# Two tiles' inverse levels side by side, and a wider spread of a slot's steps, in a gated DeltaNet and attention layer

### Which function is being tuned?

```python
h = rms_norm(x, norm1_w[l]) * (1.0 + scale1) + shift1
proj = h @ w_in[l]
...
qkv = jax.nn.silu(causal_depthwise_conv(jnp.concatenate([gq, gk, gv], axis=-1), conv_w[l]))
...
G = jnp.cumsum(g, axis=-1)
decay = jnp.exp(jnp.where(causal, G[..., :, None] - G[..., None, :], -jnp.inf))
A = jnp.where(strict, jnp.einsum('bhncd,bhnsd->bhncs', kb, k) * decay, 0.0)
L = A + jnp.eye(CHUNK, dtype=A.dtype)
sol = lax.linalg.triangular_solve(L, rhs, left_side=True, lower=True, unit_diagonal=True)
...
def step(S, inp):
    u_c, w_c, qk_c, qd_c, kd_c, dec_c = inp
    v_new = u_c - jnp.einsum('bhcd,bhde->bhce', w_c, S)
    o = jnp.einsum('bhcd,bhde->bhce', qd_c, S) + jnp.einsum('bhcs,bhse->bhce', qk_c, v_new)
    S = S * dec_c[..., None, None] + jnp.einsum('bhcd,bhce->bhde', kd_c, v_new)
    return S, o
...
mixed = jnp.concatenate([o_g, o_s], axis=-1) @ w_out[l]
x = x + gate1 * mixed
h2 = rms_norm(x, norm2_w[l]) * (1.0 + scale2) + shift2
ffn = (jax.nn.silu(h2 @ w_gate[l]) * (h2 @ w_up[l])) @ w_down[l]
x = x + gate2 * ffn
```

### What was edited?

The levels of one tile's inverse are spread over two slots: slot n has p1 of levels 1 to 3 and p2 of levels 1 and 2 of tile n, and p1 of levels 4 and 5 and p2 of levels 3 to 5 of tile n-1. The steps whose matmuls have 64 rows stand together at five positions of a slot (`group`): in each, one level step of each of the two tiles, a step of the recurrence, and kvT, KK, QK, T0 or oT. The recurrence now works on tile n-2 and the output norm on tile n-3, so the list has one slot more. The steps sw1 to sw5 have fixed positions, sm4 and sm5 stand later, the norm steps nq and nr of two tiles stand in the odd slot, and soT moves to the next slot. T and W get buffers of their own (three and four), MT three, QKm four, kdv two instead of three, and rr and vn one instead of two; lines that only follow from that are left out.

```diff
@@ -50,12 +51,18 @@
 
     late = lambda a, b: a if odd else b
 
+    def group(k, i):
+        return 0.03 + 0.2 * k + 0.001 * i
+
+
     t = n + 5
     if 0 <= t < NTILE:
-        add(0.05, "nq", t)
-        add(late(0.15, 0.62), "nr", t)
-        add(late(0.2, 0.66), "nx", t)
-        add(late(0.3, 0.72), "nT", t)
+        if odd:
+            for i in range(2):
+                add(0.05 + 0.3 * i, "nq", t + i)
+                add(0.12 + 0.3 * i, "nr", t + i)
+        add(late(0.18, 0.02), "nx", t)
+        add(late(0.3, 0.16), "nT", t)
     p = (n + 3) // 2 if odd else (n + 2) // 2
     full = p >= 8
     if 0 <= p < NPAIR:
@@ -63,71 +70,81 @@
             ccs = list(range(12)) if full else list(range(4, 12))
             add(0.0, "halo", p)
             for i, cc in enumerate(ccs):
-                add(0.02 + 0.9 * i / len(ccs), "pj", p, cc)
+                add(0.01 + 0.95 * i / len(ccs), "pj", p, cc)
             if p == 7:
-                add(0.9, "pq", p)
+                add(0.97, "pq", p)
         else:
             ccs = list(range(4, 8)) + (list(range(4)) if full else []) + list(range(8, 12))
             for i, cc in enumerate(ccs):
-                add(0.4 * i / len(ccs), "cv", p, cc)
+                add(0.1 + 0.36 * i / len(ccs), "cv", p, cc)
             if full:
                 for j in range(4):
-                    add(0.4 + 0.03 * j, "z", p, j)
-            add(0.4 * (len(ccs) - 3) / len(ccs), "sq", p)
-            add(0.53, "ab", p)
+                    add(0.46 + 0.02 * j, "z", p, j)
+            add(0.1 + 0.36 * (len(ccs) - 3) / len(ccs), "sq", p)
+            add(0.5, "ab", p)
             add(0.56, "sm1", p)
             add(0.6, "sm2", p)
             add(0.66, "sm3", p)
-            add(0.74, "sm4", p)
-            add(0.8, "sm5", p)
+            add(0.9, "sm4", p)
+            add(0.93, "sm5", p)
     t = n + 1
     if 0 <= t < NTILE:
-        add(late(0.0, 0.45), "Z", t)
-        add(late(0.12, 0.5), "kvT", t)
-        add(late(0.2, 0.6), "E", t)
-        add(late(0.32, 0.68), "KK", t)
+        add(late(0.1, 0.4), "Z", t)
+        add(late(0.28, 0.55), "E", t)
+        add(group(late(2, 3), 4), "KK", t)
         if t >= 16:
-            add(late(0.4, 0.74), "QK", t)
-        add(late(0.5, 0.78), "W0", t)
-        add(late(0.7, 0.9), "T0", t)
+            add(group(late(2, 3), 5), "QK", t)
+        add(late(0.5, 0.7), "W0", t)
+        add(group(late(3, 4), 5), "T0", t)
     t = n
     if 0 <= t < NTILE:
-        for lv in range(1, 6):
-            add(0.03 + 0.19 * (lv - 1), "p1", t, lv)
-            add(0.125 + 0.19 * (lv - 1), "p2", t, lv)
+        for lv in range(1, 4):
+            add(group(2 * lv - 2, 0), "p1", t, lv)
+        for lv in range(1, 3):
+            add(group(2 * lv - 1, 0), "p2", t, lv)
     t = n - 1
     if 0 <= t < NTILE:
+        add(group(late(1, 2), 3), "kvT", t)
+        add(group(1, 1), "p1", t, 4)
+        add(group(3, 1), "p1", t, 5)
+        for lv in range(3, 6):
+            add(group(2 * lv - 6, 1), "p2", t, lv)
+    t = n - 2
+    if 0 <= t < NTILE:
         for c in range(2):
-            add(0.04 + 0.46 * c, "kS", t, c)
-            add(0.18 + 0.46 * c, "Wr", t, c)
-            add(0.32 + 0.46 * c, "dS", t, c)
+            add(group(3 * c, 2), "kS", t, c)
+            add(group(1 + 3 * c, 2), "Wr", t, c)
+            add(0.95 if c else group(2, 2), "dS", t, c)
             if t >= 16:
-                add(0.36 + 0.46 * c, "o2", t, c)
+                add(0.955 if c else group(2, 2.5), "o2", t, c)
         if t == 15:
-            add(0.9, "flip")
-    t = n - 2
+            add(0.96, "flip")
+    t = n - 3
     if 16 <= t < NTILE:
-        add(0.06, "osq", t)
-        add(0.12, "ored", t)
-        add(late(0.2, 0.6), "ro", t)
-        add(late(0.28, 0.66), "on", t)
-        add(late(0.4, 0.74), "oT", t)
+        add(0.015, "osq", t)
+        add(0.04, "ored", t)
+        add(0.09, "ro", t)
+        add(0.14, "on", t)
+        add(group(1, 4), "oT", t)
     t = n + 3
     if 15 <= t < NTILE:
         b = t - 16
-        sw = [("sw1", b), ("sw2", b), ("sw3", b), ("sw4", b), ("sw5", b)]
+        for pos, step in zip((0.04, 0.1, 0.14, 0.2, 0.38) if odd else (0.26, 0.34, 0.57, 0.61, 0.72), ("sw1", "sw2", "sw3", "sw4", "sw5")):
+            add(pos, step, b)
         if b >= 0:
             for kvh in range(2):
-                sw += [("sc", b, kvh, 0), ("sc", b, kvh, 1), ("pv", b, kvh)]
-            sw.append(("soT", b))
-        for i, s in enumerate(sw):
-            add(late(0.08, 0.55) + late(0.85, 0.42) * i / len(sw), *s)
+                for kb in range(2):
+                    add(late(0.42, 0.76) + late(0.2, 0.1) * kvh + 0.04 * kb, "sc", b, kvh, kb)
+                add(late(0.56, 0.84) + late(0.22, 0.1) * kvh, "pv", b, kvh)
+    t = n + 2
+    if 16 <= t < NTILE:
+        add(0.05, "soT", t - 16)
     return [s for _, _, s in sorted(out)]
 
 
 def phase_a_steps():
     out = []
-    for n in range(-5, NTILE + 2):
+    for n in range(-5, NTILE + 3):
         out += slot_steps(n)
     for t in range(18):
         b = [("wo", t), ("bq", t)] if t < 16 else []
@@ -347,14 +364,15 @@
                 ("scal", 32, F32), ("lhi", 16, BF16), ("llo", 16, BF16))} for i in range(3)]
         Z = alloc(sA, [128, 512])
         DT = alloc(sA, [128, 512], BF16)
-        MT = [alloc(sA, [128, 512], BF16) for i in range(2)]
+        MT = [alloc(sA, [128, 512], BF16) for i in range(3)]
         Q = [None] + [alloc(sA, [128, 512], BF16) for i in range(5)]
-        TW = [alloc(sA, [128, 1024], BF16) for i in range(3)]
-        kdv = [alloc(sA, [128, 1024], BF16) for i in range(3)]
-        QKm = [alloc(sA, [128, 512], BF16) for i in range(3)]
+        Ts = [alloc(sA, [128, 512], BF16) for i in range(3)]
+        Ws = [alloc(sA, [128, 512], BF16) for i in range(4)]
+        kdv = [alloc(sA, [128, 1024], BF16) for i in range(2)]
+        QKm = [alloc(sA, [128, 512], BF16) for i in range(4)]
         tS = alloc(sA, [128, 512])
-        rr = [alloc(sA, [128, 256], BF16) for i in range(2)]
-        vn = [alloc(sA, [128, 256], BF16) for i in range(2)]
+        rr = alloc(sA, [128, 256], BF16)
+        vn = alloc(sA, [128, 256], BF16)
         S = alloc(sA, [128, 256])
         Sdec = alloc(sA, [128, 256])
         Sb = alloc(sA, [128, 256], BF16)
@@ -432,12 +450,12 @@
         def packed(ap, lv):
             return ap.rearrange("p (k b) -> p k b", b=BS[lv])
 
-        def tw_cols(tw, R, lv):
+        def tw_cols(t, lv):
+
             b = BS[lv]
-            nk = 512 // (2 * b)
-            base = tw[R, 0:1]
+            base, other = Ts[t % 3][:, 0:1], Ws[t % 4][:, 0:1]
             pstep = list(base.ap)[0]
-            return bass.AP(tensor=base.tensor, offset=base.offset, ap=[pstep, [512 + b, 2], [2 * b, nk], [1, b]])
+            return bass.AP(tensor=base.tensor, offset=base.offset, ap=[pstep, [other.offset - base.offset + b, 2], [2 * b, 256 // b], [1, b]])
@@ -722,17 +740,17 @@
                     lv = s[2]
                     pt, _, filled = fill(s)
                     bank_read(("T0", n) if lv == 1 else ("p2", n, lv - 1))
-                    T = TW[n % 3][:, 0:512]
+                    T = Ts[n % 3]
                     for k in range(8):
                         hs = slice(k * 64, (k + 1) * 64)
                         for R in PAR:
-                            ins = mm(packed(pt[R, k * 32:(k + 1) * 32], lv), MT[n % 2][R, hs], even(T[R, hs], lv), True, True)
+                            ins = mm(packed(pt[R, k * 32:(k + 1) * 32], lv), MT[n % 3][R, hs], even(T[R, hs], lv), True, True)
                     ins.then_inc(filled, 1)
...
@@ -934,6 +952,8 @@
                     act(cs3[n % 3][:, s[2], :], pt[:, 0:256], AF.Silu).then_inc(freed, 1)
                 elif st == "z":
                     pt, _, freed = have(s)
+                    if n >= 11 and s[2] == 0:
+                        bank_read(("oT", 2 * n - 5))
                     act(zs3[n % 3][:, s[2], :], pt[:, 0:256], AF.Silu).then_inc(freed, 1)
                 elif st == "ab":
                     kk = 96 if n >= 8 else 64
...
```

More of the change, by code:

```diff
@@ L714, in pe_program @@
                     e.wait_ge(s_W0, 2 * rank[("W0", n)] + 2)
-                    W = TW[n % 3][:, 512:1024]
+                    W = Ws[n % 4]
                     for k in range(8):
@@ L762, in pe_program @@
                     e.wait_ge(s_r, rank[("kS", n, c)] + 1)
-                    W = TW[n % 3][:, 512:1024]
-                    r = rr[rank[("kS", n, c)] % 2]
+                    W = Ws[n % 4]
+                    r = rr
                     for pr in range(4):
@@ L773, in pe_program @@
                     bank_read(("Wr", n, c))
-                    v = vn[rank[("Wr", n, c)] % 2]
+                    v = vn
                     if st == "o2":
                         bank_read(("QK", n))
-                    lhs = kdv[n % 3] if st == "dS" else QKm[n % 3]
+                    lhs = kdv[n % 2] if st == "dS" else QKm[n % 4]
```

(20 more changed lines are left out.)

### What does the profiler show before the change?

How to read it: one execution, slowest core, us unless ns; L and a number is a source line. 1 busy time by engine, 2 the same in 40 slices (tenths; PEclk the granted TensorE clock), 3 DMA queues, 4 the chain that set the end, 5 groups by cost and what they waited for, 6 DMA issues and landing times.

```text
span 1654.4 us, 46717 instructions; the slowest of 8 cores (1636.0 to 1654.4 us)
## 1 busy us (share of the span) xinstructions
PE 1396.5 (84%) x18345; PEld 842.3 (51%) x18345; DVE 752.3 (45%) x1623; ACT 592.2 (36%) x1477; POOL 100.2 (6%) x125
## 2 busy tenths in 40 slices
PE   2567878888888898988889896687899999999998
PEld 0345555666655565656556564543434444444443
DVE  4125555665644455555555566666412212212212
ACT  1443444455555454555555442135411010110110
POOL 3111000000000000000000005200341000000000
PEclk9978799898988797979788796589899999999999
DMA  9995321000000000000000008535998200101101
GB/s 166 178 150 91 62 65 35 29 28 29 28 15 15 15 15 15 16 27 11 19 15 2 2 3 162 133 122 184 180 126 82 99 1 35 68 1 64 39 1 77
DMA packets 86961, 99.50 MB, mean 60 GB/s; under 512 B 51552, under 2 KB 67168, under 8 KB 86752
## 3 DMA queue, kind: packets, MB, share of 16 engines
q0 software_dynamic: 67344, 36.37, 18.7%
q1 hardware_dynamic: 19408, 60.13, 10.9%
HBM read 115.03 MB, written 17.83 MB: 80 GB/s over the span
## 4 chain that ended last, share of the span: by engine, by line
PE 66%; ACT 10%; DMA 10%; DVE 7%; issue 6%; POOL 0%; DVEq 0%; ACTq 0%; SPq 0%; POOLq 0%
PE ps L873 14%; PE ps L644 10%; PE ps L883 9%; DMA arena<-w_gate 6%; PE ps L660 5%; ACT arena L923 4%; PE ps L729 3%; PE ps L745 3%; DMA arena<-w_ada 2%; PE ps L843 2%; PE ps L743 2%; PE ps L802 2%; DMA arena<-b_ada_b 2%; PE ps L700 1%; PE ps L583 1%
## 5 line engine op out<-in xcount | busy, mean ns | idle before, releaser
L873 PE MATMUL ps<-arena 128*128 128x512 bf16 x1408 | 307.7, 380 | 7.4 <-DMA arena<-w_gate 6.6
L644 PE MATMUL ps<-arena 128*128 128x256 bf16 x1536 | 216.8, 291 | 16.4 <-ACT arena L923 8.6
L873 PEld LDWEIGHTS ps<-arena 128*128 128x128 bf16 x1408 | 136.8, 98 | 177.6 <-issue 16.7
L1028 ACT ACTIVATE arena<-ps 128x512 f32<-128x512 f32 x88 | 52.5, 597 | 370.5 <-PE ps L873 370.4
L1313 DVE TENSOR_TENSOR arena<-arena,ps 128x512 bf16<-128x512 f32 x88 | 60.5, 688 | 251.5 <-PE ps L873 247.4
L644 PEld LDWEIGHTS ps<-arena 128*128 128x128 bf16 x1536 | 145.8, 103 | 55.1 <-issue 28.9
L883 PE MATMUL ps<-arena 128*128 128x512 bf16 x704 | 152.6, 379 | 0.0
L1194 DVE TENSOR_TENSOR arena<-arena,ps 128x512 bf16<-128x512 bf16 x128 | 87.5, 684 | 74.4 <-PE ps L745 74.4
L928 ACT ACTIVATE arena<-ps 128x256 bf16<-128x256 f32 x160 | 62.3, 389 | 155.5 <-PE ps L644 147.5
L660 PE MATMUL ps<-arena 128*128 128x256 bf16 x640 | 97.7, 285 | 23.3 <-ACT arena L934 19.8
L745 PE MATMUL ps<-arena 64*64 64x32 bf16 x2560 | 106.1, 187 | 12.9 <-DVE arena L1185 12.1
(11 more groups left out here) (174 smaller groups left out, 1909.6 us busy)
## 6 DMA issues: line engine op xcount, KB each, us to landing
arena<-xo SPq DMA_DIRECT2D x32, 512.0 KB, 3.8
arena<-w_ada POOLq DMA_DIRECT2D x12, 1024.0 KB, 19.9
arena<-xp SPq DMA_DIRECT2D x16, 512.0 KB, 7.2
x_rows<-arena SPq DMA_DIRECT2D x16, 512.0 KB, 3.4
arena<-x_rows SPq DMA_DIRECT2D x16, 512.0 KB, 3.2
y<-arena SPq DMA_DIRECT2D x16, 512.0 KB, 2.6
arena<-w_down POOLq DMA_DIRECT2D x22, 256.0 KB, 23.5
arena<-w_gate POOLq DMA_DIRECT2D x22, 256.0 KB, 16.3
```

The lines of the kernel that those rows point to most:

```text
L644: ins = mm(pt[:, 0:256], win3[:, kc, c0:c0 + 128], hT3[n % 2][:, kc, :], kc == 0, kc == 7)
L873: ins = e.matmul(pt[:, :], lhsT=blocks[k][:, kc, :], rhs=h2T3[:, kc, t0:t0 + 512], start=kc == 0, stop=kc == 7)
```

### How fast was the old version?

| before | value |
|---|---|
| time, median of 3 runs | 1688.27 us (1662.83 to 1715.02) |
| the profiled execution, its own time | 1655.9 us |
| its span on the slowest core | 1654.4 us |
| TensorE matmul busy, whole span | 1396.5 us (84%) |
| TensorE busy, VectorE busy, ScalarE busy, 420 to 620 us | 172.9, 104.2, 106.0 us |
| TensorE busy, 820 to 950 us | 112.0 of 130 us, granted clock 0.86 |
| TensorE busy, 950 to 1050 us | 79.4 of 100 us, granted clock 0.77 |
| TensorE busy, 1200 to 1655 us (FFN) | 442.8 of 455 us, granted clock 1.00 |
| idle of TensorE before the level steps, 50 to 950 us | L729 13.7, L743 12.4, L745 7.8 us |
| idle before projection (L644) and convolution (L660), 50 to 950 us | 16.2 and 22.0 us |

### What did the forecast say?

TensorE was taken to bound the mixer. The sum was 1655.9 - 43 - 25 - 27 + 20 + 10 = 1591 us, predicted as 1590 us, with 1535 to 1650 us to hold it 8 times in 10.

### What happened to the run time?

New time over old: 1.077, so slower.

The changed kernel takes 1790.1 us (median of 4 runs, 1786.3 to 1793.9), and the ratio to the kernel before is 1.077, with a 95% interval of 1.073 to 1.082: 7.7% slower. Some executions of all these kernels are disturbed by a lower clock on one die; they are left out of this ratio and of all that follow, and out of the times given for the experiments, so the kernel before counts as 1661 to 1664 us.

What follows compares the result with a forecast made beforehand.

Steps and rivals of the forecast that it cites:

- TensorE bounds the mixer: Between 420 and 620 us TensorE is busy 172.9 of 200 us, while VectorE has 104 and ScalarE 106.
- The waits of sw5, sm4 and soT go (43 us): Own-tile stretch: other work placed between sw4 and sw5, sm3 and sm4, pv and soT saves some 43 us.
- The waits before the level steps of the inverse go (25 us): Other-half stretch: a second tile's level between p1 and p2 takes about 25 us of 33.9 us idle time.
- The clock comes back (27 us): If TensorE's long waits go, a third of the clock's missing tenth over 800 us returns, some 27 us.
- New waits (10 us): Projection and convolution keeping two banks, single rr and vn, and bunched VectorE passes add about 10 us.
- Grouping saves at turns between shapes (counted as nothing): Grouping the 64-row steps may save a little at each turn between shapes; nothing was counted for it.
- The longer end (20 us): One more slot at the end, with granted clock 0.77 and little other work left, adds about 20 us.
- The strongest other side (1700 us: VectorE overrun by the groups): Groups overrun VectorE, 32 slots each gain two 1.5 us waits, clock stays 0.89; near 1700 us; over 2% slower: 0.09.

### Why was the prediction wrong?

The forecast was 1590 us, the time is 1790 us. The main cause, outright: TensorE now runs through its steps on the two shared PSUM banks (projection, convolution, nT, attention) one right after the other, because the 64-row steps, which have banks of their own and used to stand between them, were bunched into five groups. Many shared steps then wait for ScalarE or VectorE to empty a bank, mostly in short waits, and the time at the lower clock grows with them. Most of the loss lies in the own-tile stretch, from the start of sm1 for the eighth pair of tiles to that for the last pair: it took 581.2 us before and takes 676.8 us. With nothing changed in the changed kernel but the distance within the groups (0.035 of a slot instead of 0.001, with W0 and T0, two steps that prepare the next tile, a little later to suit), the kernel took 1738 us instead of 1790 us and this stretch 622.6 us. With the other steps at their old positions, the same edit made the stretch 621.5 us instead of 653.3 us.

- **TensorE bounds the mixer.** Right: ScalarE and VectorE work as much as before, and the stretch grew by 95.6 us, of which 65.4 us are new idle time of TensorE.
- **The waits of sw5, sm4 and soT go (43 us).** Half right. The new positions alone, put into the kernel before, brought the gaps of 1.2 us and more from 47.3 to 32.8 us. In the changed kernel the waits of sm4 and soT are all but gone between 420 and 820 us, but sw5 waits 19.0 us there instead of 19.8: less for its input, more for its bank. One of the three was misread: sm4 was taken to stand behind sm3, but its 11.4 us ended with ScalarE's pass that empties nT's bank (around 638.5 us in the trace before), while sm3's output stood ready from 633.7 us. It was a wait for a shared bank, the very kind that the change makes more of.
- **The waits before the level steps of the inverse go (25 us).** Right in itself, and even more: idle time before the level groups fell from 54.4 to 13.5 us over the run. But before projection and convolution it rose from 39.7 to 90.9 us, and the stretch of the other half's tiles, where the gain was looked for, became 12.1 us longer (334.4 to 346.5 us). What filled the gaps of the inverse had until then filled the gaps of the shared banks.
- **The clock comes back (27 us).** Wrong in sign. It fell from 0.89 to 0.82 between 420 and 620 us; in the own-tile stretch the time at its lower level, 1.2 GHz, rose from 146.9 to 255.9 us. TensorE's busy time in the stretch, with 8734 matmuls instead of 8781, grew by 30.2 us (507.1 to 537.3), which is about what the clock cost outside of the idle time. The fall follows waits: the same 16 matmuls take 0.42 us before one of 3.76 us and 0.58 us after it. The Trainium skill, "TensorE: Matmul & The Clock Gate", Part 1, says that idleness is what lowers TensorE's clock and activity what releases it; the trace agrees, with 0.42 us ahead of the wait and 0.58 us behind it.
- **New waits (10 us).** This is the step that failed. They were named rightly (the two banks of projection and convolution came first in the list), but the 10 us stood on no measured wait. TensorE's idle time in the own-tile stretch alone grew by 65.4 us net, 43.9 us of it in gaps of 0.2 to 1.2 us, which became 112 instead of 36. Its waits for ScalarE grew from 34.5 to 101.3 us, with ScalarE as busy as before (298 and 297 us).
- **Grouping saves at turns between shapes (counted as nothing).** This belongs to the failed step: the grouping was looked at only as a saving, and it cost 54.2 us in the stretch. That the bunched steps were useful filling was not seen.
- **The longer end (20 us).** Right: 20.5 us from the last sm1 to the end, and the kernels with the inverse over two slots have 673 to 683 us there (one has 698 us, in an execution 13 us above its kernel's median), those with it in one slot 654 to 665 us.
- **The strongest other side (1700 us: VectorE overrun by the groups).** The right place, but mostly the wrong engine and too small. TensorE's waits for VectorE went from 33.5 to 30.5 us; the three largest between 420 and 820 us, 14.5, 12.4 and 8.4 us, are for ScalarE. VectorE has a share all the same: bunching raised the waits for it from 21.1 to 30.5 us, and with the old positions from 29.3 to 40.2 us.

Put on one after the other, the parts add up as follows. In the own-tile stretch, 581.2 us before: the new positions of the shared steps alone, in the kernel before, 606.9 us (+25.7); with the inverse over two slots, its buffers and the later recurrence and output norm, but the 64-row steps spread, 622.6 us (+15.7); with them bunched, and W0 and T0 earlier as the change has them, 676.8 us (+54.2). The times of these four kernels are 1662, 1713, 1738 and 1790 us. The order matters: with the old positions of the shared steps the inverse over two slots cost 40.3 us (621.5 us) and bunching 31.8 us on top. What the part of the inverse over two slots consists of is open. The output norm that now follows at once behind the last o2 of its tile belongs to it: ScalarE stood 2.32 us before ro at the start of an even slot, and that chain alone, put into the kernel before, cost 22 us, its extra table loads included. The single rr and vn were not tried by themselves, nor were the places of W0 and T0.

### What carries over to other kernels?

Steps with banks of their own are the filling between steps that share banks: before grouping like with like, list for each engine which steps queue on the same buffers, and keep something else between two of them for as long as the emptying takes. In a kernel with in-order engines, moving a step to hide one wait takes the filling away from another; price the waits that appear, from the time that ScalarE and VectorE need to empty a bank (here ScalarE took 0.4 us for a projection and 2.9 us for nT), before counting those that go. Many short waits count like few long ones, and the lower clock came with them too: the new positions alone made the long gaps 14.5 us less and the short ones 23.4 us more, and the time at the lower clock rose from 146.9 to 170.8 us.

### What did the runs show of the hardware?

Where ro (a logarithm and an exponential) stands within the convolutions (silu), ScalarE loads a table on the way to it and another on the way back. With the output norm's steps later in the slot there are 45 loads instead of 35, each of 1283 ns. The Trainium skill, "ScalarE: Activation LUTs", section "What ACT_TABLE_LOAD costs", gives 1283 ns for the load, and the trace agrees. It adds about 1380 ns of draining at each switch, which this trace doesn't show: at such a switch the load starts 0.02 us after the end of the pass ahead of it, and the next pass 0.02 us after the load's end (836.63 + 0.38 and 837.03; 837.03 + 1.28 and 838.33).

Kernels with the same matmuls differed in TensorE's time at the lower clock level from 146.9 to 272.8 us in one stretch, by the order of their steps and the buffers between them.
